# A streaming encoder layer on one core: local attention of the first query tile with its own 128 keys

## The chip, the cores and the metric

The kernel runs on one core of a Trainium2 chip. The metric is the device time of one execution in microseconds (us). Before the change it is 1166.66 us (median of 3 runs, 1165.98 to 1166.88).

## What is computed

One layer of an encoder, for 512 frames of a new stream (the prompt) and 8 running streams of 16 frames each, 640 tokens in all. An input projection `x @ w_in` feeds three branches: a gated delta rule, a sliding-window attention and a cross-attention into 256 memory tokens. Each branch is multiplied by its output matrix and by a sigmoid gate; then come an output projection, a layer norm, a feed-forward block with 4096 hidden units and a second layer norm.

The change concerns the sliding-window attention of the prompt. Windows are rounded to chunks of 64 frames: a query sees its own chunk and the two before it. There are 8 query heads and 2 key heads of width 64, and a learned sink per head joins the softmax:

```
key_chunk = jnp.arange(nc)[:, None] - WIN_CHUNKS + jnp.arange((WIN_CHUNKS + 1) * CHUNK)[None, :] // CHUNK
valid = (key_chunk >= 0)[:, None, None, None, :]
s = jnp.where(valid, s, -jnp.inf)
p = jax.nn.softmax(jnp.concatenate([s, sink], axis=-1), axis=-1)[..., :-1]
```

Queries 0 to 127 (two chunks) so never see a key past 127.

## The kernel before

Each engine has one program, written out by hand; semaphores order the engines among themselves, and every engine works strictly in the order of its own program. The stages are: input projection (product of three matmuls on split high and low parts, helper `product3`, L740), delta rule, attention, gates and branch products ("mix"), output projection, feed-forward.

**The attention stage** works on a list `UNITS` of 32 units. The first are `("wp", 0, m)` for m = 0 to 3: window attention of query tile 0 (128 queries) for head pair m. They are units 0 to 3 below. Then come four `ws` units (window attention of the streams), two `mp` and one `ms` (cross-attention), and after them query tiles 1 to 3 in the same way. Each unit handles two heads (or two streams) at once, 128 queries against 256 keys each. For tile t the keys are those of tiles t-1 and t; for tile 0 they are those of tiles 0 and 1, and the mask `win0` puts -1e30 on all that a query doesn't see, which is every key of tile 1.

A unit goes through these steps:
- TensorE `scores`: two matmuls over 64 rows into a PSUM bank pair (L1047 for `wp`; L1057 and L1058 for `ws`).
- VectorE `front`: scale and mask (L1621), the negated maximum (L1632), the minimum with the sink (L1633), the sink's exponent (L1634).
- ScalarE `exponentials`: one exponential with a running sum per head (L2187), one for the sinks (L2191).
- VectorE `back`: denominator (L1641), reciprocal (L1642), normalising (L1645).
- TensorE `probs_turned`: four 128x128 transposes into PSUM bank 4 (L1084).
- ScalarE `turned`: copy to `pT_sb` (L2198).
- TensorE `values`: for `wp` four products, eight instructions (L1101).
- ScalarE `outputs`: copy of the result (L2212).

TensorE's loop over n runs `scores(n)`, then possibly a `piece`, then `probs_turned(n-2)` and `values(n-3)`. VectorE's loop runs `front(n)` and then `back(n-1)`; ScalarE's runs `exponentials(n)`, `turned(n-2)`, `outputs(n-3)`.

**The pieces** lie between the units: 24 products (`piece`, `product3` of 24 matmuls each, L740) of the first gate and the first branch. `PIECE_STEP` says at which n: the first at n = 1, 2, 3, 5 and 6. The weights of a piece are loaded by a DMA on SyncE's queue (L511) into one of two slots, split by ScalarE (`piece_high`, L2106) and GpSimd (`piece_low`, L2472). `piece_high(k)` stands in ScalarE's program ahead of `exponentials` of the same n.

**The end of the delta rule** lies inside the first three units: the table `AFTER` puts, behind `front(n)` and `exponentials(n)` of n = 0, 1 and 2, the remaining steps of its output: `oh` (ScalarE, the high part, L2163), `og` (VectorE, L1580 and L1583), `ol` (VectorE, the low part, L1587). `piece(2)` is the first to read that output and waits until all five `ol` are done:

```
if n == 2:
    pe.wait_ge(sem("op_out"), TT)
```

The functions that the change touches, and what calls them, with the line numbers of the profile:

Of the kernel before, what the change touches and what calls it, by code (L numbers as in the profile page):

```python
# [15 lines left out]
ALU = mybir.AluOpType  # L16
# [170 lines left out]
def build(nc, xT, memT, w_h, w_ab, w_mem, w_piece, w_mix, w_tiles, conv_w, conv_s, dt_b, a_log, norm_w,  # L187
          sinks, sinks_row, ln1, ln2, s0, ckT, cvT, cv, cmkT, cmv, consts,
          o_y, o_ps, o_pconv, o_pk, o_pv, o_pm, o_ss, o_sconv, o_skT, o_svT):
    with ExitStack() as ctx:  # L190
# [255 lines left out]
        NU = len(UNITS)  # L446
        PIECE_STEP = [1, 2, 3, 5, 6] + [p * (NU + 1) // (PIECES - 1) for p in range(5, PIECES)]
        W_SCALE, M_SCALE = 64 ** -0.5, P ** -0.5

        def factor_raw(name, p):  # L450

# [278 lines left out]
        def _(pe):  # L730
# [156 lines left out]
            def tok(t):  # L887
                return slice(t * P, (t + 1) * P)
# [147 lines left out]
            def scores(n):  # L1036
                kind, t, m = UNITS[n]
                if n < 2:
                    bank_read(2 * n, 2 * n + 1)
                else:  # L1040
                    pe.wait_ge(sem("exp_out"), n - 1)
                b = sc_ps[n % 2]
                if kind == "wp":
                    k0 = max(t - 1, 0) * P
                    for g in range(2):
                        r = slice(64 * g, 64 * g + 64)
                        mm = pe.matmul(b[:, g, :], h3[r, W_Q + m, tok(t)],  # L1047
                                       h3[r, W_K, k0:k0 + 256], start=True, stop=True)
                if kind == "ws":
                    pe.wait_ge(sem("ck_in"), 32)  # L1050
                    pe.wait_ge(sem("qs_out"), 1)
                    for e in range(2):
                        j = 2 * m + e
                        for g in range(2):
                            r = slice(64 * g, 64 * g + 64)
                            q = qs_sb[r, j, :, :].rearrange("p m t -> p (m t)")
                            pe.matmul(b[r, e, 0:P], q, ck_sb[r, j, :], start=True, stop=True)  # L1057
                            mm = pe.matmul(b[r, e, P:], q, h3[r, W_K, NP:TOK],  # L1058
                                           start=True, stop=True)
                if kind == "mp":  # L1060
                    pe.wait_ge(sem("mkT_out"), 2)
                    for u in range(2):
                        mm = pe.matmul(b[:, u, :], h3[:, M_Q + 2 * m + u, tok(t)],  # L1063
                                       mkT[:, 2 * m + u, :], start=True, stop=True)
                if kind == "ms":
                    pe.wait_ge(sem("cm_in"), 64 * (m + 1))
                    for e in range(2):
                        for h in range(H):
                            mm = pe.matmul(b[32 * h:32 * h + 32, e, :],
                                           h3[:, M_Q + h, NP + 32 * m:NP + 32 * m + 32],  # L1070
                                           cm[:, e, 0, h * 256:h * 256 + 256], start=True, stop=True,
                                           tile_position=(0, 32 * h))
                mm.then_inc(sem("sc_mm"), 1)

            def probs_turned(n):
                pe.wait_ge(sem("prob_out"), n + 1)
                if n == 0:
                    bank_read(4)
                else:
                    pe.wait_ge(sem("pT_out"), n)  # L1080
                b = ps[4]
                for u in range(2):
                    for st in range(2):
                        mm = pe.transpose(b[:, (2 * u + st) * P:(2 * u + st + 1) * P],  # L1084
                                          sm_sb[n % 3][:, u, st * P:(st + 1) * P], ident)
                mm.then_inc(sem("pT_mm"), 1)

            def values(n):
                kind, t, m = UNITS[n]
                pe.wait_ge(sem("pT_out"), n + 1)  # L1090
                if n == 0:
                    pe.wait_ge(sem("vtok_out"), 2)
                else:
                    pe.wait_ge(sem("at_out"), n)
                b, pT = ps[5], pT_sb[n % 2]
                if n and UNITS[n - 1][0] == "ms":
                    pe.transpose(b[:, 3 * P:4 * P], ms_rows, ident)
                if kind == "wp":
                    for st in range(2):
                        for u in range(2):  # L1100
                            mm = pe.matmul(b[64 * u:64 * u + 64, 0:P], vtok[max(t - 1, 0) + st][:, 64 * u:64 * u + 64],  # L1101
                                           pT[:, u, st, :], start=st == 0, stop=st == 1)
                for u in range(2):
                    for st in range(2):
                        go = dict(start=st == 0, stop=st == 1)
                        if kind == "mp":
                            c = 512 + (2 * m + u) * P
                            mm = pe.matmul(b[:, u * P:(u + 1) * P], mkv[:, st, c:c + P], pT[:, u, st, :], **go)  # L1108
                    if kind == "ws":
                        for st in range(2):  # L1110
                            for g in range(2):
                                r = slice(64 * g, 64 * g + 64)
                                mm = pe.matmul(b[r, u * 64:u * 64 + 64], vtok[4][:, r] if st else cv_sb[:, 2 * m + u, r],
                                               pT[:, u, st, r], start=st == 0, stop=st == 1)
                    if kind == "ms":
                        for st in range(2):
                            for h in range(H):
                                c = 512 * st + h * P
                                r = slice(32 * h, 32 * h + 32)
                                mm = pe.matmul(b[r, 0:P], pT[:, u, st, r], cm[:, u, 1, c:c + P],  # L1120
                                               start=u == 0 and st == 0, stop=u == 1 and st == 1,
                                               tile_position=(0, 32 * h))
                mm.then_inc(sem("pv_mm"), 1)
# [234 lines left out]
        def _(dve):  # L1358
# [248 lines left out]
            def front(n):  # L1607
# [9 lines left out]
                if n >= 3:  # L1617
                    dve.wait_ge(sem("pT_mm"), n - 2)
                if kind == "wp":
                    mask = const("win0" if t == 0 else "win")  # L1620
                    then_wait(dve.scalar_tensor_tensor(s, b, W_SCALE, mask.unsqueeze(1).to_broadcast([P, 2, 256]),  # L1621
                                                       ALU.mult, ALU.add))
                    sink, nsink = sinkb[:, m::4], nsinkb[:, m::4]
                else:
                    dve.tensor_scalar(s[:, :, 0:P], b[:, :, 0:P], W_SCALE, None, ALU.mult)
                    for e in range(2):
                        x = 112 - ST * (2 * m + e)
                        last = dve.scalar_tensor_tensor(s[:, e, P:], b[:, e, P:], W_SCALE,
                                                        const("snew")[:, x:x + P], ALU.mult, ALU.add)
                    then_wait(last)  # L1630
                    sink, nsink = sinkc.to_broadcast([P, 2]), nsinkc.to_broadcast([P, 2])
# [4 lines left out]
            def back(n):  # L1636

                i = n % 3
                dve.wait_ge(sem("exp_out"), n + 1)
                if UNITS[n][0] in ("wp", "ws"):  # L1640
                    then_wait(dve.tensor_tensor(den[i], den[i], es[i], ALU.add))  # L1641
                then_wait(dve.reciprocal(rden[i], den[i]))  # L1642
                if UNITS[n][0] == "ms":
                    then_wait(dve.tensor_tensor(rden[i], rden[i], pair, ALU.mult))
                dve.tensor_tensor(sm_sb[i], sm_sb[i], rden[i].unsqueeze(2).to_broadcast([P, 2, 256]), ALU.mult  # L1645
                                  ).then_inc(sem("prob_out"), 1)

            def first_gated(c):
# [288 lines left out]
        def _(act):  # L1937
# [240 lines left out]
            def exponentials(n):  # L2178
# [5 lines left out]
                    act.wait_ge(sem("pT_mm"), n - 2)  # L2184
                b = sc_ps[n % 2]
                for u in range(2):
                    ins = act.activation(sm_sb[i][:, u, :], sm_sb[i][:, u, :] if window else b[:, u, :], ACT.Exp,  # L2187
                                         bias=nm[i][:, u:u + 1], scale=1.0 if window else M_SCALE,
                                         accum_out=den[i][:, u:u + 1])
                if window:  # L2190
# [3 lines left out]
            def turned(n):  # L2194
                act.wait_ge(sem("pT_mm"), n + 1)
                if n >= 2:
                    act.wait_ge(sem("pv_mm"), n - 1)
                act.copy(pT_sb[n % 2].rearrange("p u s q -> p (u s q)"), ps[4][:, :]  # L2198
                         ).then_inc(sem("pT_out"), 1)

            def outputs(n):
# [375 lines left out]
```

## Time and profile before

| | |
|---|---|
| time, median of 3 runs | 1166.66 us (1165.98 to 1166.88) |
| the profiled execution | 1166.63 us, span 1164.8 us |
| TensorE matmul busy | 1137.5 us, 98% of the span |
| VectorE, ScalarE, GpSimd busy | 616.6, 450.8, 145.6 us |
| mean granted clock of TensorE | 0.996 |
| attention stage | from 338.47 to about 499 us |

How to read it: PE is TensorE's matmuls, PEld its weight loads, DVE VectorE, ACT ScalarE, POOL GpSimd, SP SyncE. Busy times overlap. The chain that ended last is followed back from the last instruction to whatever released each one; its shares say who set the end.
### The profile page before, as it was taken

What the parts mean: (1) busy time and instruction counts of PE and PEld (TensorE: products, weight loads), DVE (VectorE), ACT (ScalarE), POOL (GpSimd) and SP (SyncE); (2) the same over time, 40 slices, a digit from 0 to 9 for tenths busy, and PEclk for the clock granted to TensorE, in tenths of its full rate; (3) what the DMA queues carried; (4) which work ended last, traced back from release to release, by engine and by line L of the source; (5) the groups of instructions that cost most, each with busy time, mean ns of one, the idle gap of its engine ahead of it and who ended that gap; (6) DMA issues with size and microseconds to landing.
All of it is one profiled execution on the core that took longest, in us unless ns stands there. A gap on an engine that the chain in (4) does not pass through costs nothing.

```text
span 1164.8 us, 17950 instructions
## 1 busy us (share of the span) xinstructions
PE 1137.5 (98%) x7217; PEld 1015.6 (87%) x7217; DVE 616.6 (53%) x958; ACT 450.8 (39%) x857; POOL 145.6 (12%) x101
## 2 busy tenths in 40 slices
PE   8999998999998999999999999999999999999997
PEld 8999986676668888899999988998899899889975
DVE  3765447332376455543343236446696278348647
ACT  4453455314464454632122133231365136315620
POOL 3233214121441122210000001000000000000000
PEclk9999999999999999999999999999999999999999
DMA  6223232007262332232212261123122322322132
GB/s 229 73 74 111 80 102 22 19 1 217 69 229 89 109 100 78 87 118 82 81 54 81 87 220 37 37 72 124 58 73 73 109 73 73 108 73 74 55 127 91
DMA packets 53515, 106.78 MB, mean 92 GB/s; under 512 B 10910, under 2 KB 31942, under 8 KB 52294
## 3 DMA queue, kind: packets, MB, share of 16 engines
q1 hardware_dynamic: 53446, 105.81, 28.0%
q8 instruction: 49, 0.80, 0.3%
q14 instruction: 20, 0.16, 0.0%
HBM read 99.32 MB, written 7.40 MB: 92 GB/s over the span
## 4 chain that ended last, share of the span: by engine, by line
PE 80%; DVE 3%; ACT 1%; issue 1%; DMA 0%; DVEq 0%
PE psum L740 26%; PE psum L1184 24%; PE psum L1303 13%; PE psum L878 3%; PE psum L857 3%; PE psum L836 2%; PE psum L1084 1%; PE psum L1101 1%; PE psum L860 1%; PE psum L1063 1%; PE psum L1047 1%; PE psum L884 1%; PE psum L1108 1%; DMA work<-memT 0%; DVE arena L1520 0%
## 5 line engine op out<-in xcount | busy, mean ns | idle before, releaser
L1603 DVE TENSOR_TENSOR w_low<-raw,w_high 128x1024 fp32r<-128x1024 f32 (+2 forms) x56 | 75.9, 1356 | 94.3 <-ACT w_high L2175 93.9
L2175 ACT CAST w_high<-raw 128x1024 fp32r<-128x1024 f32 (+2 forms) x56 | 64.7, 1156 | 128.7 <-PE psum L1184 103.8
L1184 PE MATMUL psum<-w_high,hid_low 128*128 128x512 f32 x280 | 109.0, 389 | 0.0
L1184 PE MATMUL psum<-w_high,hid_high 128*128 128x512 f32 x280 | 109.0, 389 | 0.0
L1184 PE MATMUL psum<-w_low,hid_high 128*128 128x512 f32 x280 | 108.9, 389 | 0.0
L740 PE MATMUL psum<-x_high,w_high 128*128 128x320 f32 x368 | 86.8, 310 | 1.4 <-DVE w_low L1603 1.4
L740 PE MATMUL psum<-x_high,w_low 128*128 128x320 f32 x368 | 86.5, 309 | 0.0
L740 PE MATMUL psum<-x_low,w_high 128*128 128x320 f32 x368 | 86.5, 309 | 0.0
L740 PE MATMUL psum<-xa_high,wa_high 128*128 128x320 f32 x320 | 74.8, 315 | 2.2 <-DVE xa_low L1379 2.2
L740 PE MATMUL psum<-xa_high,wa_low 128*128 128x320 f32 x320 | 73.5, 311 | 0.0
L740 PE MATMUL psum<-xa_low,wa_high 128*128 128x320 f32 x320 | 73.3, 311 | 0.0
L740 PEld LDWEIGHTS psum<-x_high,w_high 128*128 128x128 f32 x368 | 62.2, 188 | 1.9 <-ACT arena L2335 1.6
L740 PEld LDWEIGHTS psum<-x_high,w_low 128*128 128x128 f32 x368 | 62.3, 188 | 0.0
L740 PEld LDWEIGHTS psum<-x_low,w_high 128*128 128x128 f32 x368 | 62.3, 188 | 0.0
L1184 PEld LDWEIGHTS psum<-w_high,hid_low 128*128 128x128 f32 x280 | 52.6, 188 | 10.9
L1184 PEld LDWEIGHTS psum<-w_low,hid_high 128*128 128x128 f32 x280 | 52.6, 188 | 10.9
L1184 PEld LDWEIGHTS psum<-w_high,hid_high 128*128 128x128 f32 x280 | 52.6, 188 | 10.7
L1689 DVE SCALAR_TENSOR_TENSOR arena<-psum,arena 128x320 f32<-128x320 f32 x32 | 14.2, 486 | 82.7 <-ACT arena L2272 82.7
L2433 POOL TENSOR_TENSOR wa_low<-ring,wa_high 128x1024 fp32r<-128x1024 f32 x18 | 45.1, 2503 | 96.2 <-ACT wa_high L1943 96.2
L740 PEld LDWEIGHTS psum<-xa_high,wa_high 128*128 128x128 f32 x320 | 53.7, 190 | 3.4 <-ACT xa_high L1955 1.8
L740 PEld LDWEIGHTS psum<-xa_low,wa_high 128*128 128x128 f32 x320 | 54.1, 189 | 0.0
L740 PEld LDWEIGHTS psum<-xa_high,wa_low 128*128 128x128 f32 x320 | 53.9, 189 | 0.0
(379 smaller groups left out, 2700.3 us busy)
## 6 DMA issues: line engine op xcount, KB each, us to landing
raw<-w_tiles SPq DMA_DIRECT2D x60, 512.0 KB, 3.5
raw<-w_mix SPq DMA_DIRECT2D x15, 768.0 KB, 4.3
ring<-w_h SPq DMA_DIRECT2D x18, 512.0 KB, 3.6
ring<-w_piece SPq DMA_DIRECT2D x24, 256.0 KB, 2.7
pair_raw<-w_tiles SPq DMA_DIRECT2D x12, 512.0 KB, 4.4
work<-cmkT SPq DMA_DIRECT2D x8, 512.0 KB, 4.1
work<-cmv SPq DMA_DIRECT2D x8, 512.0 KB, 5.4
mem_w<-w_mem SPq DMA_DIRECT2D x11, 256.0 KB, 2.7
```

The costliest lines, as they stand in the source:

```text
L740: mm = pe.matmul(ps[b0 + half][:, 0:HALF], weights[weight][:, c], act[part][:, k, half * HALF:(half + 1) * HALF], start=start and k == 0 a ...
L836: mm = pe.matmul(ps[6 + st][:, :], mem_sb[:, k, st * P:(st + 1) * P], mem_w[m % 3], start=k == 0, stop=k == KT - 1)
L857: pe.matmul(ps[6 - f % 2][:, :], w, x3[:, k, 0:NP], start=k == 0, stop=k == KT - 1)
L860: mm = pe.matmul(ps[7][:, 0:P], w, x3[:, k, NP:TOK], start=k == 0, stop=k == KT - 1)
L878: mm = pe.matmul(b[:, h, :], lhsT(h), rhs(h), start=True, stop=True)
L884: mm = pe.transpose(b[:, h, :], src(h), ident)
L1184: mm = pe.matmul(column_quads(ps[bank][:, :]), act[part][:, k, tok(t)], column_quads(weights[weight])[:, :, kk * P:(kk + 1) * P], start=st ...
L1303: mm = pe.matmul(b, factor[name][weight][:, k * P:(k + 1) * P], tokens[part][:, k], start=k == 0 and i == 0, stop=k == 3 and i == 2)
L1603: dve.tensor_tensor(w_low[slot][:, 0:width], raw[slot][:, 0:width], w_high[slot][:, 0:width], ALU.subtract).then_inc(sem("low_out"), 1)
L1689: last = dve.scalar_tensor_tensor(gated[s][:, x], ps[4 * s + h][:, 0:HALF], 1.0 / ALPHA, sg[s][:, x], ALU.mult, ALU.mult)
L2175: act.copy(w_high[slot][:, 0:width], raw[slot][:, 0:width]).then_inc(sem("high_out"), 1)
L2433: pool.tensor_tensor(wa[s][1], ring[:, s * 1024:(s + 1) * 1024], wa[s][0], ALU.subtract).then_inc(sem("wa_low"), 1)
```

## The change

For units 0 to 3 the number of keys is 128 instead of 256 (`KEYS`); all other units keep 256. The scores, the scaling and masking, the maximum, the exponentials, the normalising, the transposes, their copy and the value products of these four units then cover the first 128 keys alone. The second 128 keys, left out, have probability zero in the kernel before.

```
+        KEYS = [P if u[:2] == ("wp", 0) else 2 * P for u in UNITS]
...
-                        mm = pe.matmul(b[:, g, :], h3[r, W_Q + m, tok(t)],
-                                       h3[r, W_K, k0:k0 + 256], start=True, stop=True)
+                        mm = pe.matmul(b[:, g, 0:KEYS[n]], h3[r, W_Q + m, tok(t)],
+                                       h3[r, W_K, k0:k0 + KEYS[n]], start=True, stop=True)
...
-                    for st in range(2):
+                    for st in range(KEYS[n] // P):
                         mm = pe.transpose(b[:, (2 * u + st) * P:(2 * u + st + 1) * P],
...
-                    for st in range(2):
+                    last = KEYS[n] // P - 1
+                    for st in range(last + 1):
                         for u in range(2):
                             mm = pe.matmul(b[64 * u:64 * u + 64, 0:P], vtok[max(t - 1, 0) + st][:, 64 * u:64 * u + 64],
-                                           pT[:, u, st, :], start=st == 0, stop=st == 1)
+                                           pT[:, u, st, :], start=st == 0, stop=st == last)
...
-                    mask = const("win0" if t == 0 else "win")
-                    then_wait(dve.scalar_tensor_tensor(s, b, W_SCALE, mask.unsqueeze(1).to_broadcast([P, 2, 256]),
-                                                       ALU.mult, ALU.add))
+                    mask = const("win0" if t == 0 else "win")[:, 0:KEYS[n]]
+                    s = s[:, :, 0:KEYS[n]]
+                    then_wait(dve.scalar_tensor_tensor(s, b[:, :, 0:KEYS[n]], W_SCALE,
+                                                       mask.unsqueeze(1).to_broadcast([P, 2, KEYS[n]]), ALU.mult, ALU.add))
...
-                dve.tensor_tensor(sm_sb[i], sm_sb[i], rden[i].unsqueeze(2).to_broadcast([P, 2, 256]), ALU.mult
+                s = sm_sb[i][:, :, 0:KEYS[n]]
+                dve.tensor_tensor(s, s, rden[i].unsqueeze(2).to_broadcast([P, 2, KEYS[n]]), ALU.mult
                                   ).then_inc(sem("prob_out"), 1)
...
-                    ins = act.activation(sm_sb[i][:, u, :], sm_sb[i][:, u, :] if window else b[:, u, :], ACT.Exp,
+                    x = sm_sb[i][:, u, 0:KEYS[n]]
+                    ins = act.activation(x, x if window else b[:, u, :], ACT.Exp,
                                          bias=nm[i][:, u:u + 1], scale=1.0 if window else M_SCALE,
...
-                act.copy(pT_sb[n % 2].rearrange("p u s q -> p (u s q)"), ps[4][:, :]
+                st = KEYS[n] // P
+                act.copy(pT_sb[n % 2][:, :, 0:st], ps[4][:, :].rearrange("p (u s q) -> p u s q", u=2, s=2)[:, :, 0:st]
                          ).then_inc(sem("pT_out"), 1)
```

The maximum (L1632) reads `s` and so becomes shorter with it.

## Rows read from the trace of the kernel before

**Rows 1.** The page: TensorE's busy time, and the chain's shares by engine.
```profile
PE 1137.5 (98%) x7217; PEld 1015.6 (87%) x7217; DVE 616.6 (53%) x958; ACT 450.8 (39%) x857; POOL 145.6 (12%) x101
...
PE 80%; DVE 3%; ACT 1%; issue 1%; DMA 0%; DVEq 0%
```

**Rows 2.** The chain of waits, 338 to 367 us: start, length, what (merged with its count).
```profile
338.47 0.72 PE psum L1047 x4
...
340.01 0.70 DVE small L1632
...
341.12 1.09 ACT work L2187 x4
...
342.31 0.52 ACT o_high L2163
...
348.03 0.69 DVE work L1645
...
350.46 0.05 ACT ring L2187
...
352.19 0.70 DVE o_low L1587
...
353.14 5.24 PE psum L740 x24
358.38 0.44 PE psum L1084 x4
358.82 0.59 PE psum L1101 x8
359.41 0.37 PE psum L1057 x4
...
362.72 3.72 PE psum L740 x24
```

**Rows 3.** TensorE's timeline: start, length, instructions, idle time before them and its releaser.
```profile
349.36 0.70 PE L1047 MATMUL psum<-arena 64*128 64x256 f32 x4
353.14 0.87 PE L740 MATMUL psum<-o_high,piece_high 128*128 128x320 f32 x2 [3.08 <-DVE o_low L1587]
```

**Rows 4.** TensorE by stretches: length, busy (instructions), granted clock, DMA share, GB/s.
```profile
352.00:353.00 1.00, 0.00 (x0) 1.00 1.06 422
353.00:354.00 1.00, 0.86 (x3) 0.51 0.86 348
```

**Rows 5.** Groups by shape, 325 to 400 us: count, busy, mean ns, idle before.
```profile
L2187 ACT ACTIVATE work<-work,small 128x256 f32<-128x256 f32 x12 | 6.0, 503 | 14.1 <-DVE small L1634 14.1
L2198 ACT COPY work<-psum 128x512 f32<-128x512 f32 x10 | 5.8, 582 | 6.1 <-PE psum L1084 6.1
...
L1621 DVE SCALAR_TENSOR_TENSOR work<-psum,cst 128x512 f32<-128x512 f32 x4 | 2.7, 686 | 2.1 <-PE psum L1047 2.1
...
L1625 DVE TENSOR_SCALAR work<-psum 128x256 f32<-128x256 f32 x3 | 1.3, 423 | 5.3 <-PE psum L1058 5.3
...
L2212 ACT COPY arena<-psum 128x128 f32<-128x128 f32 x4 | 1.1, 270 | 0.0
```

**Rows 6.** Timeline of VectorE, GpSimd and ScalarE.
```profile
342.86 0.69 DVE L1587 TENSOR_TENSOR o_low<-arena,o_high 128x512 fp32r<-128x512 f32 x1 [0.38 <-ACT o_high L2163]
...
344.90 0.16 DVE L1633 TENSOR_TENSOR small<-small 128x2 f32<-128x2 f32 x1
...
364.93 1.28 DVE L1633 TENSOR_TENSOR small<-small 128x2 f32<-128x2 f32 x1
...
343.42 1.27 POOL L2472 TENSOR_TENSOR piece_low<-ring,piece_high 128x512 fp32r<-128x512 f32 x1 [7.70 <-ACT piece_high L2106]
348.28 1.57 POOL L2472 TENSOR_TENSOR piece_low<-ring,piece_high 128x512 fp32r<-128x512 f32 x1 [3.59 <-ACT piece_high L2106]
...
364.90 1.29 POOL L2472 TENSOR_TENSOR piece_low<-ring,piece_high 128x512 fp32r<-128x512 f32 x1 [9.74 <-ACT piece_high L2106]
...
347.58 0.62 ACT L2106 CAST piece_high<-ring 128x512 fp32r<-128x512 f32 x1 [0.58 <-DMA ring<-w_piece]
```

## The prediction

> **What bounds the kernel now.** I read the page first. TensorE is busy for 98% of the span and makes 80% of the chain that ended last; VectorE has 3% of it and ScalarE 1% [rows 1]. So a cut on VectorE or ScalarE is worth something only in a stretch where TensorE waits for them, and a cut on TensorE is worth its own length wherever TensorE never waits. The second view is the chain of waits around the changed work. The four changed units (first query tile, head pairs 0 to 3; I call them units 0 to 3) sit at the start of the attention stage. From 338.47 to 353.14 the chain there is not TensorE's: it runs from unit 0's scores through VectorE (scale and mask L1621, maximum L1632), ScalarE (exponentials L2187, then the copy L2163) and VectorE again (L1587), three times, once for each of units 0, 1 and 2, with unit 0's normalising L1645 in the third round [rows 2]. It ends at the third L1587, which `piece(2)` waits for; from 353.14 on every step is TensorE's. The third view is TensorE's own timeline: its last work before is unit 3's scores, started at 349.36, and it then stands idle for 3.08 us [rows 3]. The fourth is the clock by stretches: from 352 to 353, with no matmul at all, it is still 1.00; from 353 to 354 it is 0.51, so `piece(2)` starts at 1.2 GHz instead of 2.4 [rows 4]. That is why its 24 matmuls took 5.24 us where the next piece's 24 took 3.72 [rows 2].
>
> **Part 1, the serial stretch.** What a half-length instruction costs: on VectorE 512 elements per partition take 0.686 us (L1621) and 256 take 0.423 (L1625), so 0.26 less for each of L1621, L1632 and L1645. ScalarE copies 512 in 0.582 and 128 in 0.270, 0.81 ns an element, so an exponential of 128 instead of 256 (now 0.503) loses 0.10, and the two of a unit 0.21 [rows 5]; the ends are 0 and half of 0.503, and I take the slope since it is the same engine at both lengths. Half-width scores are not in the trace as such: unit 0's four instructions take 0.72, four over 64 rows and 128 columns (L1057) 0.37 [rows 2]. The ends are no gain and 0.35; I take 0.25, near the second, since rows and columns are the same and only the stationary width differs.
>
> Along the chain up to `piece(2)`: scores of unit 0, 0.25; L1621 and L1632 of units 0, 1 and 2, 3 x 0.53 = 1.58; exponentials of units 0, 1 and 2, 3 x 0.21 = 0.63; L1645 of unit 0, 0.26. Sum 2.72. The copies L2163 and the subtractions L1587 keep their length. VectorE's other work in each round (L1580, L1583 for the delta-rule output) moves up with L1621 and L1632. In the first round L1587 then waited another 0.38 for ScalarE's copy L2163 [rows 6]; the exponentials' 0.21 comes off that wait and 0.17 of it stays, so ScalarE still sets the pace.
>
> Two things take some of it back. The first is GpSimd: `piece_low(1)` runs from 343.42 to 344.69 and unit 1's L1633, a sum of two tiny SBUF operands, starts at 344.90, just behind it. At 364.93 the same L1633 began 0.03 after a `piece_low` and took 1.28 instead of 0.16: it lasted until GpSimd was through [rows 6]. `piece_low(1)` hangs on the same ScalarE copy as L1587 and moves up with it, while the L1621 and L1632 between L1587 and L1633 become 0.53 shorter; L1633 would then come 0.33 before GpSimd's end. I take 0.33 as lost (ends: 0 and 0.53). The Trainium skill, GPSIMD Engine Reference, Specifications, says that GpSimd's SBUF interface is shared with VectorE and contended by VectorE instructions with two SBUF inputs. It speaks against the change, because shorter VectorE work meets GpSimd more often; by it L1587 of unit 2 could lose up to 0.1 more against `piece_low(2)`, and the sum below would be 5.65.
>
> The second is a transfer. `piece_high(2)` stands on ScalarE ahead of unit 2's exponentials and waited 0.58 for its DMA, until 347.58, then ran to 348.20 [rows 6]. The transfer is issued at a time that the change does not touch, so unit 2's exponentials cannot start before 348.1. They started at 350.46 [rows 2]; with all gains up to there (2.72 - 0.21 - 0.33 = 2.18) they would start at 348.28. So the transfer is met but not yet late. Its low part on GpSimd ended at 349.85 [rows 6], before `piece(2)` would start. Part 1 gives 2.72 - 0.33 = 2.39: `piece(2)` at 350.75. Ends: 1.5 (no gain from scores and exponentials) and 2.6 (the transfer).
>
> TensorE gets there in time: `piece(1)` waits for `piece_low(1)`, which comes earlier by unit 0's gains (0.99), so it ends at 347.6; unit 0's two transposes and unit 3's scores follow until about 348.3.
>
> **Part 2, the clock.** The gap shrinks from 3.08 to about 2.4 us. In the trace the clock was still 1.00 in the stretch 2.0 to 2.9 us into the gap and fell behind it [rows 3, 4]. So I take it that 2.4 us leaves it at 2.4 GHz; then `piece(2)` takes 3.72 instead of 5.24 and 1.52 is won. Ends: 0 and 1.52.
>
> **Part 3, TensorE's own work.** From `piece(2)` on TensorE is the chain, so what it no longer does counts in full. Four transposes took 0.44; two take 0.22 less, for units 1, 2 and 3 (unit 0's lie in the idle stretch): 0.66. Eight value matmuls took 0.59 [rows 2]; four take 0.30 less, for all four units: 1.18. Together 1.84. Unit 3's scores lie before `piece(2)`, in idle time, and count nothing. The halved ScalarE copies into `pT_sb` and unit 3's VectorE and ScalarE work are hidden under TensorE: in that stage VectorE waits for TensorE (5.3 us in front of L1625 alone, rows 5), so nothing that TensorE needs is late if it comes 0.3 to 0.5 sooner per unit. If that cover were gone, the 1.84 would shrink, at worst to 0. The Trainium skill, TensorE: Matmul & The Clock Gate, Back-to-back issue gap, says that a stream of small matmuls is spaced by both weight load and matmul. By it the half-width scores could give nothing and the sum would be 0.25 less; the transposes and value matmuls go away with their weight loads, so there it changes nothing.
>
> The other 28 units keep their shapes; their copy into `pT_sb` is only written with one more dimension, cost 0, hidden as above. No wait, semaphore or DMA is added.
>
> **Sum.** 2.39 + 1.52 + 1.84 = 5.75 us off the profiled execution's 1166.63 (span 1164.8 and 1.8 around it), which is 0.03 under the median of the runs: 1160.9.
>
> **Rivals.**
> 1. The clock falls all the same. For it: idle before `piece(2)` is still over 2 us, and TensorE's work before it is lighter than now. Against it: the clock's 1.00 from 352 to 353. Gain 2.39 + 1.84 = 4.23: 1162.4.
> 2. The transfer in front of `piece_high(2)` lands later than it did, up to where it holds unit 2's exponentials at their old time. For it: ScalarE already waited for it, and after the change it would wait 2 us. Against it: nothing ahead of it in its queue changes. Then only part 3 is left: 1164.8.
> 3. TensorE's saved 1.84 turns into waits for VectorE or ScalarE in units 4 to 8, because a unit's serial chain is not shorter there. For it: TensorE did wait in that chain before. Against it: VectorE's 5.3 us. Gain 3.91: 1162.7.
> 4. Slower: the SBUF interface that VectorE and GpSimd share. Place: the 20 `piece_low`s after `piece(3)`. Once VectorE's phase against GpSimd has shifted, L1633 or L1645 could meet a `piece_low` in unit after unit, 1.28 - 0.16 = 1.12 each. VectorE's slack absorbs the first such wait in a unit, so it decides from two in one unit on, or from where `prob_out` is TensorE's last wait; six that reach TensorE (6.7) outweigh the gain of 5.75, and eight make it 0.2% slower or more: 1169.8. Against it: in the trace such meetings occur already and TensorE hardly ever waits behind them.
> 5. The masked half costs nothing to leave out because something else sets the end of the stretch: 1166.6. Nothing in the chain speaks for it.
>
> **Chances.** What a measurement can tell from no change is 0.2%, 2.3 us. Forecast 0.60 (its own range 1160.0 to 1161.9), rival 1 0.19, rival 2 0.08, rival 3 0.07, rival 4 0.03, rival 5 0.03. Forecast and rivals 1 and 3 are faster by over 0.2%: 0.86. Rivals 2 and 5 lie within it: 0.11. Rival 4 is slower: 0.03. The range goes from the largest ends (2.6 + 1.52 + 1.84 = 5.96, and 0.9 for the spread between the runs) to the small end of rival 1 (1.5 + 1.84 = 3.3): 1159.8 to 1163.3.
>
> **What the new profile would show.** Right: `piece(2)` starts near 350.7 behind an idle stretch of about 2.4 us and its 24 matmuls take about 3.7; no stretch at 0.5 between 350 and 360; units 0 to 3 with 128x256 on VectorE at 0.42, two transposes at 0.22 and four value matmuls at 0.30; unit 1's L1633 longer than 0.16; span near 1159.0. Wrong on part 1: `piece(2)` later than 351.5. Wrong on part 2: 0.5 again behind the gap. Wrong on part 3: new TensorE idle time between 355 and 400. The forecast as a whole is wrong if the time is over 1163.3.

## The result, and the profile after

Five runs of the changed kernel beside five of the kernel before, on the same chip: 1159.24 us median (1157.87 to 1161.91) against 1166.45 (1165.65 to 1166.88). The ratio is 0.9947 with an interval of 0.9933 to 0.996; on the 1166.66 that the prediction started from it is 1158.8 to 1162.0. The forecast of 1160.9 lies in that interval, and the ratio itself stands for 1160.5. The median is 1.7 below the forecast and 0.6 below the lower end of the range, 1159.8. Two later comparisons of the same program gave 1161.0 and 1160.16. The profiled execution took 1161.14, with a span of 1159.2.

The page of the kernel after, to be read against [rows 1]: busy time by engine, then the chain's shares.

```profile
PE 1133.5 (98%) x7193; PEld 1012.1 (87%) x7193; DVE 612.9 (53%) x958; ACT 449.2 (39%) x857; POOL 145.9 (13%) x101
...
PE 80%; DVE 2%; DMA 1%; ACT 1%; issue 1%; SPq 0%; DVEq 0%
```

There are 24 TensorE instructions fewer, 4.0 us less of TensorE's time and 3.7 less of VectorE's. The chain of waits around the changed units answers to [rows 2].

```profile
340.52 7.33 DMA ring<-w_piece
...
347.87 0.54 ACT piece_high L2110
348.41 0.86 ACT ring L2192 x4
...
349.36 0.52 ACT o_high L2167
...
349.90 0.70 DVE o_low L1589
...
350.85 3.76 PE psum L741 x24
354.61 0.22 PE psum L1085 x2
354.83 0.37 PE psum L1103 x4
355.20 0.37 PE psum L1058 x4
```

`piece(2)` (L741) starts at 350.85, where the forecast said 350.75; its 24 matmuls take 3.76 where they took 5.24; the two transposes (L1085) take 0.22 and the four value matmuls (L1103) 0.37. A step that [rows 2] did not have stands at its head: a transfer, followed by `piece_high(2)` (L2110). TensorE's timeline and its stretches answer to [rows 3, 4]; the bracket is the idle time before the row and what ended it, and the number behind a stretch's count of instructions is the granted clock.

```profile
347.97 0.49 PE L1048 MATMUL psum<-arena 64*128 64x128 f32 x4
350.85 0.53 PE L741 MATMUL psum<-o_high,piece_high 128*128 128x320 f32 x2 [2.39 <-DVE o_low L1589]
```

```profile
349.00:350.00 1.00, 0.00 (x0) 1.00 0.88 356
350.00:351.00 1.00, 0.15 (x1) 1.00 0.31 90
351.00:352.00 1.00, 1.00 (x8) 1.00 1.11 289
```

The idle stretch is 2.39 long and the clock stays at 1.00, 2.4 GHz, on both sides of it.

To compare executions I cut the attention stage at four marks: its start (unit 0's scores), the start of `piece(2)`, the end of its 24 matmuls, and the end of the stage (the start of the 1152 matmuls of L740 or L741 that follow it). All numbers are differences of starts and lengths in each trace's chain of waits and timeline. Line numbers of one statement differ a little from kernel to kernel. Behind the stage the traces agree within 0.6 us (665.6 to 666.2 to the end of the span).

| execution | stage starts at | to `piece(2)` | its 24 matmuls | rest of the stage | whole stage |
|---|---|---|---|---|---|
| before | 338.47 | 14.67 | 5.24 | 140.39 | 160.30 |
| before, again | 337.10 | 14.67 | 6.49 | 140.38 | 161.54 |
| after | 338.68 | 12.17 | 3.76 | 138.86 | 154.79 |
| after, again | 338.02 | 12.14 | 3.77 | 138.85 | 154.76 |
| after, third | 337.13 | 12.15 | 5.29 | 138.86 | 156.30 |
| e1, TensorE's cut alone | 336.47 | 15.54 | 6.52 | 138.85 | 160.91 |
| e2, the other engines' cut alone | 337.21 | 12.14 | 3.76 | 140.39 | 156.29 |
| e3, before with a filler | 337.17 | 14.49 | 3.77 | 140.38 | 158.64 |
| e4, earlier load | 335.48 | 13.23 | 5.30 | 138.86 | 157.39 |
| e5, output earlier | 338.32 | 13.01 | 3.76 | 138.85 | 155.62 |
| e6, both | 338.27 | 13.12 | 3.76 | 138.86 | 155.74 |
| e7, gate first | 335.12 | 11.30 | 3.77 | 138.85 | 153.92 |
| e8, after with a filler | 337.42 | 12.46 | 4.08 | 138.86 | 155.40 |

Between the first two profiles the stage lost 160.30 - 154.79 = 5.51: 2.50 up to `piece(2)` (part 1), 1.48 in its matmuls (part 2) and 1.53 in the rest (part 3). The forecast had 2.39, 1.52 and 1.84. The two profiled executions differ by 5.49 as a whole (1166.63 and 1161.14), so in them the stage is all of it. The medians differ by 7.2; no trace shows an execution of the median, so where the other 1.7 lies is not shown. The stage's start does move by over 1 us between executions of one program (338.47 and 337.10 of before; 338.68, 338.02 and 337.13 of after), though nothing ahead of it was changed. The clock is one reason that the traces show. The same stretch in `after` and in `after_third` (its columns: length, then busy time and count of TensorE, its weight loads, VectorE, ScalarE and GpSimd, the granted clock, the DMA share, GB/s):

```profile
80.00:90.00 10.00, 10.00 (x65) 9.74 (x65) 7.19 (x10) 5.77 (x10) 3.00 (x2) 0.84 0.19 54
```

```profile
80.00:90.00 10.00, 10.00 (x76) 9.74 (x75) 7.39 (x10) 5.77 (x10) 3.24 (x2) 1.00 0.17 54
```

At a mean clock of 0.84 TensorE got 11 instructions less done in these 10 us. It had no idle time there: in the first trace of before a run of small matmuls (four columns wide, L790 and L791) starts at 83.68, and the clock is 1.00 up to 86 and 0.50 from 87 to 90. The two profiles of before differ in the same way, 0.84 in the one with the stage at 338.47 and 1.00 in the one with 337.10. It is not the only reason: `after_again` has 1.00 there and starts its stage at 338.02, and `e2` below has 0.83 and starts it at 337.21. So one execution differs from the next by one to two us for reasons that are not the change, and the marks of the stage are the better measure of its parts.

### The profile page after: what moved, and what is told of

It reads as the page before. It is cut to its first block, busy times and chain, and to the rows that moved or that the text cites. A ratio compares the mean times of both kernels' runs of the same rounds, so it can differ in the third digit from the quotient of the medians.

```text
span 1159.2 us, 17902 instructions
## 1 busy us (share of the span) xinstructions
PE 1133.5 (98%) x7193; PEld 1012.1 (87%) x7193; DVE 612.9 (53%) x958; ACT 449.2 (39%) x857; POOL 145.9 (13%) x101
## 4 chain that ended last, share of the span: by engine, by line
PE 80%; DVE 2%; DMA 1%; ACT 1%; issue 1%; SPq 0%; DVEq 0%
PE psum L741 26%; PE psum L1186 24%; PE psum L1305 13%; PE psum L879 3%; PE psum L858 3%; PE psum L837 2%; PE psum L1085 1%; PE psum L861 1%; PE psum L1064 1%; PE psum L1103 1%; PE psum L885 1%; PE psum L1048 1%; DMA ring<-w_piece 1%; PE psum L1110 1%; DMA work<-memT 0%
## 5 line engine op out<-in xcount | busy, mean ns | idle before, releaser
L741 PE MATMUL psum<-x_high,w_high 128*128 128x320 f32 x368 | 86.8, 310 | 1.4 <-DVE w_low L1605 1.4
L741 PE MATMUL psum<-x_low,w_high 128*128 128x320 f32 x368 | 86.5, 309 | 0.0
L741 PE MATMUL psum<-x_high,w_low 128*128 128x320 f32 x368 | 86.5, 309 | 0.0
L741 PE MATMUL psum<-xa_high,wa_high 128*128 128x320 f32 x320 | 74.7, 315 | 2.3 <-DVE xa_low L1381 2.3
L741 PE MATMUL psum<-xa_high,wa_low 128*128 128x320 f32 x320 | 73.5, 311 | 0.0
L741 PE MATMUL psum<-xa_low,wa_high 128*128 128x320 f32 x320 | 73.4, 311 | 0.0
L741 PEld LDWEIGHTS psum<-x_high,w_high 128*128 128x128 f32 x368 | 62.2, 188 | 1.9 <-ACT arena L2341 1.6
L741 PEld LDWEIGHTS psum<-x_low,w_high 128*128 128x128 f32 x368 | 62.4, 188 | 0.0
L741 PEld LDWEIGHTS psum<-x_high,w_low 128*128 128x128 f32 x368 | 62.3, 188 | 0.0
L741 PEld LDWEIGHTS psum<-xa_high,wa_high 128*128 128x128 f32 x320 | 53.7, 190 | 3.5 <-ACT xa_high L1959 2.7
L741 PEld LDWEIGHTS psum<-xa_low,wa_high 128*128 128x128 f32 x320 | 54.0, 190 | 0.0
L741 PEld LDWEIGHTS psum<-xa_high,wa_low 128*128 128x128 f32 x320 | 54.0, 189 | 0.0
```

What stands on the lines that cost most here:

```text
L741: mm = pe.matmul(ps[b0 + half][:, 0:HALF], weights[weight][:, c], act[part][:, k, half * HALF:(half + 1) * HALF], start=start and k == 0 a ...
```

## Experiments

**The same two kernels again.** Part 2 rested on one execution of each kernel, so both were profiled again with nothing edited, `after` twice.

> The kernel before once more, for a second trace of it. Its first trace has 160.3 us from unit 0's scores to the end of the attention stage, of them 5.24 for piece(2) at the lower clock. Theory: the fall of the clock lasts longer or shorter with the execution (3.8 to 6.5 us for piece(2)'s 24 matmuls), and where the transfer for piece_high(2) lands early, piece_low(2) on GpSimd meets unit 0's normalising on VectorE and piece(2) starts 0.9 later; so the stage takes 158.8 to 162.5. Rival: the stage always takes 160.3 and all scatter lies ahead of it.

> The changed kernel once more, for its scatter (1157.87 to 1161.91 in five runs, where the kernel before had 1165.65 to 1166.88). Theory A: the transfer in front of piece_high(2), now on the chain (landed 347.85 in the first trace), lands at other times in other executions; then the trace shows another landing time and piece(2)'s start moves with it, one for one. Theory B: the fall of the clock at 87 us, far ahead of the change, comes in some executions and not in others; then a run near 1158 has a mean clock of 0.998 to 0.999 and no stretch at 0.5 there, and piece(2) starts at the same distance from the stage's start (338.7) as before. Median expected 1159 to 1161 by both.

> The changed kernel, as the measure for the two below on the same chip. Theory: piece(2) at 12.1 to 12.2 after the stage's start and 138.85 from its end to the end of the stage, as in both traces so far; clock at 1.00 in piece(2). If the clock falls there in this trace (24 matmuls over 4 us), part 2 of the change's gain is not certain in each execution.

`before_again`: 1166.34 (10 runs) against 1166.18, ratio 0.9999 (0.999 to 1.0009). Its stage agrees with that of before to 0.01 in parts 1 and 3, but its `piece(2)` took longer still:

```profile
351.77 6.49 PE psum L740 x24
```

So the time that the clock takes from `piece(2)` is not one number: against the 3.76 of `after` it is 1.48 in the one execution and 2.73 in the other.

`after_again`: 1161.0 (7 runs) against 1166.68, ratio 0.9954 (0.9939 to 0.997). Here ScalarE's `piece_high(2)` came earlier against the stage's start than in `after` (346.81, 8.79 behind 338.02; in `after` 347.87, 9.19 behind 338.68). The first of these fences is ScalarE's timeline of `after_again`, the second that of `after`, the third the chain of `after_again`.

```profile
346.81 0.62 ACT L2110 CAST piece_high<-ring 128x512 fp32r<-128x512 f32 x1 [1.79 <-DMA ring<-w_piece]
```

```profile
347.87 0.62 ACT L2110 CAST piece_high<-ring 128x512 fp32r<-128x512 f32 x1 [2.18 <-DMA ring<-w_piece]
```

```profile
347.50 0.17 DVE small L1637
...
347.69 0.05 ACT ring L2192
...
349.21 0.70 DVE o_low L1589
...
350.16 3.77 PE psum L741 x24
```

The transfer came 0.40 earlier and `piece(2)` only 0.03, so its start does not follow the transfer one for one: VectorE's L1637 released unit 2's exponentials in its place. In `after` the two arrive together, as the prediction's "met but not yet late" has it.

`after_third`: 1160.16 (5 runs) against 1166.64, ratio 0.9943 (0.9929 to 0.9957). Part 1 is as in the other two, and this time the clock fell. TensorE's row, and its stretches:

```profile
349.28 0.53 PE L741 MATMUL psum<-o_high,piece_high 128*128 128x320 f32 x2 [2.37 <-DVE o_low L1589]
```

```profile
348.00:349.00 1.00, 0.00 (x0) 1.00 0.35 139
349.00:350.00 1.00, 0.72 (x5) 1.00 0.38 143
350.00:351.00 1.00, 1.00 (x8) 0.87 1.03 324
351.00:352.00 1.00, 1.00 (x6) 0.50 1.08 406
```

The gap is 2.37, 0.02 shorter than in `after`, and yet the clock goes to half after the matmuls have begun again (the mean of 0.87 puts the step near 350.7, some 1.5 us behind their start); the 24 take 5.29. This one trace is enough to refute "2.4 us leaves it at 2.4 GHz" as a rule.

**The change cut in two.** `e1` keeps the transposes, their copy and the value products at one half and gives the rest back its 256 keys; `e2` does the reverse. In `e2` the second pair of transposes and of value products repeats the first half into places that nobody reads.

```
e1  -  mm = pe.matmul(b[:, g, 0:KEYS[n]], h3[r, W_Q + m, tok(t)], h3[r, W_K, k0:k0 + KEYS[n]], ...
    +  mm = pe.matmul(b[:, g, :], h3[r, W_Q + m, tok(t)], h3[r, W_K, k0:k0 + 256], ...
    (scaling, mask, maximum, normalising and exponentials likewise over all 256)
e2  -  for st in range(KEYS[n] // P):
    +  for st in range(2):
    +      x = min(st * P, KEYS[n] - P)       # transposes from sm_sb[...][:, u, x:x + P]
    -  for st in range(last + 1):
    +  for st in range(2):
    +      x = P * max(st - last, 0)          # values into b[..., x:x + P]
```

> Part 3 alone: TensorE's transposes, the copy behind them and the value products of units 0 to 3 cover 128 keys; scores, masking, maximum, exponentials and normalising stay at 256. Theory (sum of three parts): 1.84 us less than before, 1164.7, with piece(2) at about 353.1 behind 3.1 us of idle time and the clock falling there as before. Rival (the saved TensorE time turns into waits in units 4 to 8): under 1 us, 1165.7 or more.

> Parts 1 and 2 alone: scores, masking, maximum, exponentials and normalising of units 0 to 3 cover 128 keys; TensorE does its four transposes and eight value instructions per unit all the same (the second halves repeat the first keys into columns that nobody uses). Theory: 2.4 (piece(2) earlier) + 1.5 (clock stays) = 3.9 less than before, 1162.6. Rival (the clock falls all the same or costs nothing): 2.4 less, 1164.1. Rival (the stretch does not bind): no change.

`e2`: 1161.35 (6 runs) against 1166.68, ratio 0.9958 (0.9944 to 0.9972), that is 5.3 less where 3.9 was expected. Part 1 is there in full (12.14), with a rest of 140.39, that of before. Its stage is 4.0 shorter than that of before and 5.25 shorter than that of `before_again`, by what the clock had cost there. `e1`: the rest is 138.85, that of `after`, so the table separates part 3 from part 1 to 0.01. Chain of `e2`, behind `piece(2)`; then that of `e1`:

```profile
349.35 3.76 PE psum L741 x24
353.11 0.44 PE psum L1086 x4
353.55 0.59 PE psum L1105 x8
```

```profile
352.01 6.52 PE psum L741 x24
358.53 0.22 PE psum L1085 x2
358.75 0.37 PE psum L1103 x4
```

The median of `e1` is 1165.2 (12 runs) against the same 1166.68: ratio 0.9988 (0.9975 to 1.0001). That is 1.5 less where 1.8 was expected; it is the size of part 3, but the interval ends just above no change, so here the trace decides and not the time. The profile shows a disturbance that I had not expected: `piece(2)` starts 0.87 later than in before. `piece_low(2)` on GpSimd was early and met unit 0's normalising (L1648 here), which took 1.56 instead of the 0.69 of [rows 2]:

```profile
345.76 1.28 POOL L2477 TENSOR_TENSOR piece_low<-ring,piece_high 128x512 fp32r<-128x512 f32 x1 [3.07 <-ACT piece_high L2109]
```

```profile
346.03 1.56 DVE L1648 TENSOR_TENSOR work<-work,small 128x512 f32<-128x512 f32 x1
```

1.56 - 0.69 = 0.87, the whole delay. The edit changes nothing ahead of this meeting. In both traces of the kernel before, `piece_low(2)` began behind the start of that normalising (by 0.25 and 0.16), and GpSimd waited in VectorE's place: it took 1.57 and 1.67 instead of 1.27. So which of the two comes first may differ by execution, and the kernel before could lose as much in some; its two traces show no such case.

**The clock alone.** `e3` is the kernel before, with three matmuls in the idle stretch whose result nobody reads; `e8` is the kernel after with two.

```
     if n == 2:
+        for _ in range(3):        # e8: range(2)
+            pe.matmul(ps[5][:, :], ident, cst[:, 0:512], start=True, stop=True)
         pe.wait_ge(sem("op_out"), TT)
```

> The kernel before with three matmuls of 128x512 that nobody reads, in TensorE's idle time ahead of piece(2) (some 2.6 of its 3.1 us), so that only the clock changes. Theory: the clock stays at 1.00, piece(2) starts at 353.1 as before and its 24 matmuls take 3.7 instead of 5.2: 1.5 less, 1165.0. Rival (the fall of the clock is not what made piece(2) long): 24 matmuls still 5.2, no change, 1166.5.

> The changed kernel with two matmuls of 128x512 that nobody reads in the idle 2.4 us ahead of piece(2). If the clock never falls there in the changed kernel: no difference from it (within 0.1%). If it falls in some of its executions (as in e4_early_load, behind 2.76 us): median 0.3 to 1.5 us less than the changed kernel's, and less scatter.

`e3`: 1163.77 (12 runs) against 1166.68, ratio 0.9978 (0.9967 to 0.9988), that is 1.4 to 3.8 less. No unit was changed and part 3 is that of before (140.38). `piece(2)` starts 0.18 earlier, since it follows the last `ol` by 0.06 instead of 0.25, and the 24 matmuls went from 5.24 and 6.49 to

```profile
351.66 3.77 PE psum L740 x24
355.43 0.44 PE psum L1084 x4
```

The 24 matmuls so show the clock's term by itself: 1.5 to 2.7, with nothing of the change in it.

`e8`: 1160.69 (5 runs) against 1166.64, ratio 0.9951 (0.9937 to 0.9965), no better than `after_third` beside it. The filler missed the first half of the idle stretch: it stands in TensorE's program behind the wait for `piece_low(2)`, so it began only after 1.30 us without work, and `piece(2)` came behind it. TensorE's timeline:

```profile
348.49 1.96 PE L1139 MATMUL psum<-cst 128*128 128x512 f32 x4 [1.30 <-POOL piece_low L2480]
349.88 0.86 PE L741 MATMUL psum<-o_high,piece_high 128*128 128x320 f32 x2
```

The stage is 0.6 longer than that of `after`. What it was to tell, whether a filler keeps the clock up in every execution of the kernel after, stays open.

**What ends part 1 now.** The chain of `after` names the transfer in front of `piece_high(2)`, then ScalarE and VectorE. `e4` issues that load earlier; `e5` moves the last `oh` and `ol` ahead of unit 2's exponentials, so that these no longer stand in their way; `e6` does both; `e7` is `e5` with ScalarE's first gate moved ahead of unit 2's exponentials.

```
e4  +  if n == 5:                     # SyncE, among the state stores
    +      sp.wait_ge(sem("piece_high"), 1)
    +      sp.wait_ge(sem("piece_low"), 1)
    +      load(piece_raw[0], w_piece[2], "piece0_in")
    -  if n >= 2:                     # the loop that loaded it until now
    +  if n >= 3:
e5  -  AFTER = {..., 1: (("oh", 2), ("og", 3), ("ol", 2)), 2: (("oh", 3), ("ol", 3))}
    +  AFTER = {..., 1: (("oh", 2), ("og", 3), ("ol", 2), ("oh", 3), ("ol", 3)), 2: ()}
e7  as e5, and on ScalarE
    +  if n == PIECE_STEP[1]:
    +      first_gate(0)              # ahead of exponentials(n)
    -  if n in PIECE_STEP[1::3]:
    +  if n in PIECE_STEP[4::3]:
```

> The changed kernel with the load of piece(2)'s weights issued before the last three state stores, so that it has landed when ScalarE comes to piece_high(2). The chain of the changed kernel names that transfer (7.33 us) as what sets piece(2)'s start. If the chain is right: piece(2) up to 0.5 us earlier than 12.17 after the stage's start. Theory of the shared interface: VectorE's own chain ends at the same time as the transfer, so nothing is won; and piece_low(2), now from 7.7 to 9.0 after the stage's start, meets unit 0's normalising (due at 8.0), which waits for it: piece(2) 0.9 later, at 13.1, and the time 0.9 more than the changed kernel's.

> The changed kernel with the last two steps of the delta rule's output (oh and ol of tile 3) moved ahead of unit 2's masking and exponentials, behind those of tile 2. Theory: piece(2)'s input is then ready 8.3 us after the stage's start, and what is late next is the transfer for piece_high(2) (8.8 to 9.2) with its cast and its low part on GpSimd: piece(2) at 10.8 to 11.2 instead of 12.17, 1.0 to 1.3 us less than the changed kernel. Rival (unit 2's later exponentials come back as waits of TensorE at the scores of unit 5): no gain.

> Both: the output's last two steps moved ahead, and the early load. If the transfer were the only thing left: piece(2) at 9.5 after the stage's start, 2.6 less than the changed kernel. Theory of the shared interface: piece_low(2), from 8.2 to 9.5, holds unit 0's denominator and normalising, so its transposes and unit 3's scores, which stand ahead of piece(2) in TensorE's program, come late: piece(2) at 11.1, 1.0 less than the changed kernel and no better than with the output's steps moved alone.

> The changed kernel with the output's last two steps moved ahead (as in e5_output_first) and the first gate (ScalarE, L2229 and L2230 of the kernel before) ahead of unit 2's exponentials, since that gate was what piece(2) waited for in e5_output_first. Theory: what is late next is piece_low(2) on GpSimd, 10.8 to 11.1 after the stage's start; piece(2) then, 1.1 to 1.4 less than the changed kernel's 12.17, idle time ahead of it 1.2 to 1.5, no fall of the clock: 1.1 to 1.4 us less in time. Rival (unit 2's exponentials, later still, hold TensorE at the scores of unit 5): less than 0.5 won, or a loss.

`e4`: 1162.32 (6 runs) against 1166.18, ratio 0.997 (0.9958 to 0.9982). With the load early, `piece(2)` starts at 13.23, 1.06 later than in `after`, near the 13.1 of the shared-interface theory, and in this execution the clock fell as well (5.30). What was held is not unit 0's normalising but an earlier step, its denominator (L1648 here, a sum of 128x2). The early `piece_low(2)` on GpSimd, and that sum on VectorE:

```profile
343.08 1.29 POOL L2482 TENSOR_TENSOR piece_low<-ring,piece_high 128x512 fp32r<-128x512 f32 x1 [2.33 <-ACT piece_high L2114]
```

```profile
343.12 1.26 DVE L1648 TENSOR_TENSOR small<-small 128x2 f32<-128x2 f32 x1
```

The sum lasts until GpSimd's end, 344.38 against 344.37. So the transfer at the head of the chain was not what to remove: in this trace the early load brings `piece_low(2)` into VectorE's serial part, which the late load of `after` misses.

`e5`: 1162.06 (6 runs), ratio 0.9968 (0.9956 to 0.998), and `piece(2)` at 13.01, where I had expected it earlier. Its last wait is another one:

```profile
351.33 0.53 PE L741 MATMUL psum<-o_high,piece_high 128*128 128x320 f32 x2 [3.04 <-ACT gate L2236]
```

```profile
348.20 1.14 DVE L1636 TENSOR_TENSOR small<-small 128x2 f32<-128x2 f32 x1
```

The gate (L2236) stands behind unit 2's exponentials on ScalarE, these behind unit 2's L1636 (the minimum with the sink), and that behind a `piece_low` that began at 348.06. My expectation failed because it followed the releaser of before and not the one next in line. `e6`: 1161.75 (5 runs), ratio 0.9961 (0.9947 to 0.9974), with `piece(2)` at 13.12, so neither the 9.5 nor the 11.1 of its expectation. It has both effects: a 128x2 sum (L1648) of 1.24 at 346.52, and the gate as the last wait.

`e7`: 1157.02 (5 runs) against 1166.64, ratio 0.9922 (0.9907 to 0.9936), beside 1160.16 for `after_third` on the same chip; all five runs (1156.79 to 1158.8) lie below those of `after_third` (1159.7 to 1161.24) and of the kernel before. Its chain:

```profile
344.36 0.63 ACT piece_high L2110
...
345.05 1.27 POOL piece_low L2480
...
346.42 3.77 PE psum L741 x24
```

`piece(2)` now waits for GpSimd alone and starts at 11.30, 0.87 earlier than in `after` (I had expected 1.1 to 1.4). The profiled executions of `after_third` and `e7` are 1161.24 and 1156.79, 4.45 apart; of the 4.38 that the table shows, 2.01 is the stage's start, 1.52 the clock's fall that this execution of `after_third` had and this one of `e7` had not, and 0.85 the earlier `piece(2)`. Only the last is shown to come from the edit; whether its gap of 1.32 also keeps the clock up each time, one trace does not say.

## Why the prediction was right or wrong

The whole was right: faster, by its forecast's three parts, in sizes that add up to 5.51 where 5.75 was forecast. The median of the first comparison fell 0.6 under the range because the range's lower end left 0.9 for the spread between runs, and the executions spread by more: the five of `after` span 4.0 us.

**Part 1, 2.39 forecast, 2.50 measured.** From the starts in both traces, what the path lost step by step (forecast in brackets): scores of unit 0, 0.21 (0.25); L1621 and L1632 of unit 0, 0.52 (0.53); exponentials of units 0, 1 and 2, 0.23, 0.21 and 0.22 (0.21 each); unit 1's VectorE round, 0.35 (0.53 less 0.33, 0.20); unit 2's round with unit 0's normalising, 0.76 (0.53 and 0.26, 0.79). VectorE's half-length rows show the 0.42 and ScalarE's the 0.40 that were worked out from [rows 5]:

```profile
339.29 0.42 DVE L1624 SCALAR_TENSOR_TENSOR work<-psum,cst 128x256 f32<-128x256 f32 x1 [0.68 <-PE psum L1048]
...
343.63 0.34 DVE L1636 TENSOR_TENSOR small<-small 128x2 f32<-128x2 f32 x1
```

```profile
348.39 0.40 ACT L2192 ACTIVATE ring<-ring,small 128x128 f32<-128x128 f32 x1
```

```profile
342.68 1.27 POOL L2478 TENSOR_TENSOR piece_low<-ring,piece_high 128x512 fp32r<-128x512 f32 x1 [6.75 <-ACT piece_high L2110]
```

The mis-sized term is "I take 0.33 as lost" to GpSimd at unit 1's L1633 (L1636 in the changed file; the prediction calls it a sum, it is the minimum with the sink, with two SBUF operands all the same). The meeting came as forecast: it started at 343.63, 0.32 before GpSimd's end at 343.95, and ended at 343.97. But most of the 0.16 that it takes anyway lay inside that wait, so 0.34 - 0.16 = 0.18 was lost and not 0.33. The other meetings have the same price: what was left of GpSimd's instruction was 1.01, 1.25, 1.12 and 1.22 in `e1`, `e4`, `e5` and `e6`, and lost were 0.87, 1.11, 0.98 and 1.09, each 0.13 or 0.14 less. The Trainium skill, GPSIMD Engine Reference, Specifications, names the contention of VectorE instructions with two SBUF inputs. The traces agree with it in `after`, `e1`, `e4`, `e5` and `e6`. By one reading of the Trainium skill, TensorE: Matmul & The Clock Gate, Back-to-back issue gap, the half-width scores could have given nothing; the 0.21 measured decides against it.

**Part 2, 1.52 forecast, 1.48 between the first two profiles, but by a step that fails.** The failing step is "So I take it that 2.4 us leaves it at 2.4 GHz". Idle time before `piece(2)`, and its 24 matmuls, over the executions without a filler:

| idle, us | execution | 24 matmuls, us |
|---|---|---|
| 1.32 | e7 | 3.77 |
| 2.06 | e6 | 3.76 |
| 2.15 | e2 | 3.76 |
| 2.36 | after, again | 3.77 |
| 2.37 | after, third | 5.29 |
| 2.39 | after | 3.76 |
| 2.76 | e4 | 5.30 |
| 3.04 | e5 | 3.76 |
| 3.08 | before; before, again | 5.24; 6.49 |
| 3.29 | e1 | 6.52 |

The clock fell behind 2.37 and stayed up behind 3.04. One trace in which it stayed up 2.0 to 2.9 us into a gap [rows 4] had shown one execution, not a limit. It fell in none of the four with up to 2.36, in two of the four from 2.37 to 3.04 and in all three above: the shorter gap goes with fewer and smaller losses, and that is all that these rows bear out. Rival 1 (the clock falls all the same) happened in one of three profiles of the kernel after. So part 2 differs between executions of one program: the kernel after lost 0 or 1.5 there, the kernel before 1.5 or 2.7. That the first two profiles gave 1.48, so near to 1.52, was luck. What decides it was not found.

**Part 3, 1.84 forecast, 1.53 measured.** The mis-sized term is "four take 0.30 less". The eight value matmuls took 0.59, and I halved that; the four that stay take 0.37, so the four left out had cost 0.22. [rows 2] held the warning: four instructions of L1057 there took 0.37 too. With it, 4 x 0.22 + 3 x 0.22 = 1.54, and the table's rest says 140.39 - 138.86 = 1.53. Why the first four of such a group take longer than the next four no run here tells apart.

**The rivals.** Rival 2 (a later transfer) fell: `piece(2)` is at 12.14 to 12.17 in three profiles, and 0.40 of the transfer's time changed that by 0.03. Rival 3 (part 3 turns into waits) fell: all of the 1.54 that the removed instructions had cost shows in the rest of the stage. Rival 4, slower by GpSimd, did not come in this kernel. Of after, then of before, the minimum with the sink and the sum behind it over the whole attention stage, with count, busy time, mean ns and idle time ahead of them:

```profile
L1637 DVE TENSOR_TENSOR small<-small 128x2 f32<-128x2 f32 x20 | 4.2, 211 | 0.7
...
L1636 DVE TENSOR_TENSOR small<-small 128x2 f32<-128x2 f32 x20 | 4.0, 199 | 0.7
```

```profile
L1633 DVE TENSOR_TENSOR small<-small 128x2 f32<-128x2 f32 x20 | 4.4, 221 | 0.7
...
L1634 DVE TENSOR_TENSOR small<-small 128x2 f32<-128x2 f32 x20 | 3.2, 161 | 0.7
```

VectorE's meetings with GpSimd cost 0.4 less at the minimum with the sink and 1.0 more at the sum behind it, but none of that reached TensorE: the rest of the stage has the whole gain of part 3. The mechanism is real, though: `e1`, `e4`, `e5` and `e6` lost 0.9 to 1.1 to it at places where the prediction had not looked. Rival 5 (nothing to gain) fell with parts 1 and 3.

## What to carry to other kernels

A cut on a helper engine is worth its length only along the stretch where the last wait is that engine's; read that stretch row by row, and beside each releaser read the one that arrives next, since in `e4` and `e5` removing the named one let `piece(2)` start later (13.23 and 13.01 against 12.17). Half of a group of instructions is not half of its time: look for a row with the small count before dividing. A term that hangs on a clock change is a chance, not a size, so profile the same program more than once before reading it from one trace, and give the range the spread between executions.

## What the runs showed of the hardware

- A VectorE instruction with two SBUF operands that started during a GpSimd `piece_low` lost what was left of `piece_low`, less 0.13 or 0.14, whatever its own size: 128x2 operations of 0.15 or 0.16 took 0.34, 1.14, 1.24 and 1.26 and ended within 0.02 of GpSimd; a 128x512 product of 0.69 took 1.56 and ended 0.55 behind it. The other way round, a `piece_low` that started during such a product took 1.57, 1.60 and 1.67 instead of 1.27 (before, `e3`, `before_again`), with 0.44, 0.47 and 0.53 of the product left. In `after`, the masking (L1624, which reads PSUM) and the maximum (L1635, one input) ran beside `piece_low(1)` and kept their 0.42.
- The granted clock went to half behind an idle stretch of 2.37 us in one execution, stayed at full speed behind 2.36 and 2.39 us in two others of the same program and behind 3.04 us in one of a nearly equal program; the cost to the 24 matmuls that follow was 0, 1.5 or 2.7 us. Elsewhere it went to half without any idle time, behind a run of matmuls of four columns (0.50 from 87 to 90 us in before and `after`).
- Four value matmuls alone took 0.37 and a group of eight 0.59, so four more cost 0.22.
